# Second layer's gate products on DVE, ScalarE's copies before its gate exponentials, and the last columns by token tile

### What does this kernel compute?

```
# two layers of the first block (x: 256 tokens, ctx: 256 tokens, D = 2048)
sh_l, sc_l, g_l = split(silu(c) @ w_mod[l] + b_mod[l], 3)
sh_c, sc_c, g_c = split(silu(c_ctx) @ w_mod[l] + b_mod[l], 3)
hl, hc = xl * (1 + sc_l) + sh_l, xc * (1 + sc_c) + sh_c
parts = hl @ w_in[l]                   # conv, attention, pool inputs and gates
out = concat([y_conv, y_attn, y_pool]) @ w_out[l]
xl = layernorm(ALPHA * xl + g_l * out_l)          # in layer 0 the same for xc
# second block, 256 tokens: attention, then
x = x + square(relu(rms_norm(x) @ w_up)) @ w_down
return rms_norm(x)
```

### What does the change do?

The weights of the last 16 modulation units (80 to 95, the second layer's gates) are multiplied by DVE, one unit before each unit of the first layer's output product, and summed over partitions by 16 one-column products on TensorE. The other 48 products stand beside the units 12 to 59. From unit 60 on the units alternate between two banks. In layer 1's `cg` and `pg` slots ScalarE's attention copies and squares go ahead of the exponential. The last four down units are streamed and split twice, once for each token tile, and the first tile's scaling and output come before the second's.

```diff
-TURNS = 12
+TURNS = 11
+GATED = 80
-WEIGHTS = W_MLP + 4 * 32
+WEIGHTS = W_MLP + 4 * 32 + 4
-PAIRED = 14
-PAIRS = 74
+PAIRED = 12
+PAIRS = 60
...
+        gate_acc = [work[:, 0, :], work[:, 1, :], a_t[:, 0, :], se[:, :]]
+        gate_sums = gemm_bank[0][:, 0:KT]
...
 # ScalarE, slot
                 take(unit, gain)
+                if chain:
+                    chain()
...
 # ScalarE, layer_in
+                    early = l == 1 and kind in ("cg", "pg")
...
-                    slot(unit, gate=gate, wide=wide, after=after,
+                    slot(unit, gate=gate, wide=wide, after=after, chain=chain if early else None,
...
 # ScalarE, the end
+                for m in range(18):
+                    split_ahead(Unit(down, 0, 16, m))
+                    if m in (4, 8, 12):
+                        square_tokens(m // 4 - 1, 0)
+                        own.inc(square_tokens(m // 4 - 1, 1), square_done, m // 4)
+                    if m == 15:
+                        own.inc(square_tokens(3, 0), square_done, 4)
+                act.wait_ge(weighed, 1)
+                scale_out(0, range(4), 0)
+                own.inc(square_tokens(3, 1), square_done, 5)
+            act.wait_ge(weighed, 2)
+            scale_out(1, range(2), 1)
...
 # DVE
+            def gate_products(k):
+
+                place, group, q = mod_place(GATED + k), k // 4, k % 4
+                dve.wait_ge(raw_full[place % RAW_SLOTS], 16 * (place // RAW_SLOTS + 1))
+                for j in range(4):
+                    w = raw[:, place % RAW_SLOTS, WIDE * j:WIDE * (j + 1)]
+                    c = cond_x[:, 4 * q + j, 2 * (SHARE - 1):2 * SHARE - 1]
+                    if q + j == 0:
+                        last = dve.tensor_scalar(gate_acc[group], w, c, None, ALU.mult)
+                    else:
+                        own.wait_own()
+                        last = stt_i(gate_acc[group], w, c, gate_acc[group], ALU.mult, ALU.add)
+                    if j < 3:
+                        own.inc_own(last)
+                own.inc(last, gate_used, k + 1)
...
+                    if l == 0:
+                        gate_products(k)
                     slot(Unit([W_OUT0, W_OUT1][l] + k), residual(l, k, k % 2, k // 2 + 1), before, after)
...
-                        later_modulation(TURNS - 1)
+                        dve.wait_ge(gate_sum, 1)
+                        gates_at = VEC_COLS["b_mod"] + GATED
+                        own.inc(stt_i(mod[:, GATED:MODS, 0], gate_sums, float(D), vec[:, gates_at:gates_at + KT],
+                                      ALU.mult, ALU.add), mod_done, TURNS + 1)
...
 # TensorE, means
                 pe.matmul(sumsq_at[l], mean_w[:], total_sq[:, 0:t], start=True, stop=False)
+                if l == 0:
+                    pe.wait_ge(gate_used, KT)
+                    pe.wait_ge(z_full, Unit(W_OUT0 + 14).taken + 1)
+                    for m in range(KT):
+                        ins = pe.matmul(gate_sums[:, m:m + 1], gate_acc[m // 4][:, P * (m % 4):P * (m % 4 + 1)], mean_w[:, 0:1],
+                                        start=True, stop=True)
+                    ins.then_inc(gate_sum, 1)
                 pe.wait_ge(cen_done, 16 * l + KT)
...
-                halfway = mod_beside(unit.fixed) if unit.fixed < PAIRS else None
-                product(unit, "wide", 1, wide_tile, halfway)
+                product(unit, "wide", 1, wide_tile)
...
-            for u in range(MODS - 4, MODS):
-                mod_product(u, 1)
...
 # TensorE, the last down product
+                for m in range(20):
+                    if m % 4 == 0 and m < 16:
+                        pe.wait_ge(down_used, 4 * c + m // 4 + 1)
+                    tokens_of = range(2) if m < 12 else range(m // 4 - 3, m // 4 - 2)
+                    by_tokens(c, Unit(down, 0, 16, m), m % 4, min(m // 4, 3) % 2, tokens_of)
```

More of the change, by code:

```diff
@@ L68, in mod_place @@
         return u + u // 4
-    return 2 * u - 18 if u < 92 else u + 78
+    return 2 * u - (20 if u < GATED else 19)
 def weight_place(n):
@@ L75, in weight_place @@
         return 5 * n + 4
-    if n < PAIRED:
-        return n + 32
-    return 2 * n + 19 if n < PAIRS else n + 92 if n < AHEAD else n + MODS
+    return n + 32 if n < PAIRED else 2 * n + (21 if n < PAIRS else 20) if n < W_IN1 else n + MODS
 def mods_before(turn):
@@ L338, in two_blocks @@
         gemm_bank, att = banks[0:2], banks[2:8]
-        def product_bank(unit):
-            return att[5] if unit.fixed == PAIRS + 1 else gemm_bank[unit.bank]
-        v_banks = [[att[2:6], [*att[0:2], gemm_bank[1], att[2]]], [[*att[3:6], gemm_bank[0]], att[0:4]]]
+        v_banks = [[att[2:6], [*att[0:2], gemm_bank[1], att[2]]], [[*att[3:6], gemm_bank[1]], att[0:4]]]
+        gate_acc = [work[:, 0, :], work[:, 1, :], a_t[:, 0, :], se[:, :]]
+        gate_sums = gemm_bank[0][:, 0:KT]
         mean_at = [att[1][:, :], att[2][:, 0:TOK]]
@@ L353, in two_blocks @@
         mod_mm = sem("mod_mm")
+        gate_used = sem("gate_used")
+        gate_sum = sem("gate_sum")
         modz_full = sem("modz_full")
@@ L416, in two_blocks @@
         f_cum = sem("f_cum")
-        out_full = [sem(f"out_full{t}") for t in range(2)]
+        out_full = [sem(f"out_full{t}") for t in range(3)]
         turned = sem("turned")
@@ L463, in _ @@
             weight_at = {weight_place(n): n for n in range(AHEAD)}
-            for place in range(PLACES):
+            for place in range(PLACES + RAW_SLOTS):
                 before = place - RAW_SLOTS
-                if before in mod_at:
+                if before in mod_at and mod_at[before] >= GATED:
+                    sp.wait_ge(gate_used, mod_at[before] - GATED + 1)
+                elif before in mod_at:
                     sp.wait_ge(mod_mm, mod_at[before] + 1)
@@ L470, in _ @@
                 load(place, place % RAW_SLOTS)
-            for n in range(RAW_SLOTS):
-                sp.wait_ge(mod_mm, MODS - RAW_SLOTS + n + 1)
-                load(PLACES + n, (PLACES + n) % RAW_SLOTS)
             with sp.Fori(0, (WEIGHTS - AHEAD - RAW_SLOTS - 2) // RAW_SLOTS) as i:
@@ L480, in _ @@
                 load(MODS + WEIGHTS - 2 + n, (PLACES + n) % RAW_SLOTS)
-            for n in range(4):
-                for t in range(2):
-                    sp.wait_ge(out_full[t], n + 1)
+            for t in range(2):
+                for n in range(4):
+                    if t == 0:
+                        sp.wait_ge(out_full[0], n + 1)
+                    else:
+                        sp.wait_ge(out_full[1 + n // 2], n % 2 + 1)
                     sp.dma_start(out[:, t, WIDE * n:WIDE * (n + 1)].rearrange("p (a f) -> p a f", a=2),
@@ L569, in _ @@
             mixers(1)
[L570 to L573, removed]
+            for t in range(2):
+                one_mean, one_rstd = token_mean[:, t:t + 1], token_rstd[:, t:t + 1]
+                pool.wait_ge(token_var, t + 1)
+                own.inc_own(pool.tensor_scalar(one_mean, one_mean, 1.0 / D, RMS_EPS, ALU.mult, ALU.add))
+                own.wait_own()
+                own.inc(pool.tensor_tensor(one_rstd, one_mean, power[:, 0:1], ALU.pow), token_done, t + 1)
         @block.scalar
@@ L596, in take @@
                 if unit.fixed == PAIRS + 1:
-                    act.wait_ge(mod_done, TURNS - 1)
+                    act.wait_ge(mod_done, TURNS)
                 elif not unit.early(V_UNITS[0] + 1):
                     act.wait_ge(z_used, unit.taken + 1 - unit.back)
-                source = product_bank(unit)
+                source = gemm_bank[unit.bank]
                 if gain is None:
@@ L645, in values, with slot @@
                 take_v(1, 1, range(4), 2 * first + 16)
-            def slot(unit, gate=None, wide=True, after=None, last=False, gain=None, between=None, late=False):
+            def slot(unit, gate=None, wide=True, after=None, last=False, gain=None, between=None, late=False, chain=None):
                 if not (last or between and late):
@@ L741, in layer_in, with chain @@
                         gate = 16 * l + 4 * p + gate
[L743 to L746, removed]
+                    early = l == 1 and kind in ("cg", "pg")
+                    def chain():
+                        if kind in ("cu", "cg"):
                             n = 3 if l == 0 else 2
@@ L763, in after @@
                             own.inc(squares, ss_full, 8 * l + head + 1)
+                    def after():
+                        if kind == "ag":
+                            softmax(tiles(l, h), range(n_tiles))
+                        elif not early:
+                            chain()
                         if l == 0 and p == 3 and s in (8, 10):
@@ L771, in after @@
                                 late_tile(k)
-                    if l == 0 and unit.fixed > PAIRED and (unit.fixed - PAIRED) % 16 == 15:
+                    if l == 0 and (unit.fixed - PAIRED) % 16 == 15:
                         take_mod(8 + (unit.fixed - PAIRED) // 16, 1, 1)
@@ L822, in layer_out @@
```

(99 more changed lines are left out.)

### Where does the old version spend its time?

The page is one execution under the profiler, slowest core; times in us unless marked ns, Lnnn a source line. Parts: engine busy times, 40 slices in busy tenths (PEclk is TensorE's granted clock), DMA queues, the critical chain, the costliest instruction groups (busy, mean ns, idle before and its releaser), DMA issues.

```text
span 2980.6 us, 41444 instructions
## 1 busy us (share of the span) xinstructions
PE 2914.7 (98%) x15374; PEld 2391.0 (80%) x15374; DVE 1814.0 (61%) x2929; ACT 1303.0 (44%) x1991; POOL 99.1 (3%) x156
## 2 busy tenths in 40 slices
PE   7999999999999899999999999999999999999998
PEld 5777777777777688888787888888888888888886
DVE  2355544544644627777785577778877556465564
ACT  2333232323422624445456454445656445354453
POOL 0000000101000001111000000000000000000000
PEclk8999999999999999999999999999999999999999
DMA  9843434343455323344453544544555555555553
GB/s 374 335 166 153 170 142 162 150 171 141 180 191 203 134 99 129 141 144 148 145 190 115 184 174 156 174 165 166 187 183 197 193 188 183 198 184 196 187 193 127
DMA packets 76147, 523.19 MB, mean 176 GB/s; under 512 B 8800, under 2 KB 11360, under 8 KB 13920
## 3 DMA queue, kind: packets, MB, share of 16 engines
q1 hardware_dynamic: 71872, 509.64, 46.7%
q0 software_dynamic: 2688, 8.91, 0.8%
q10 hardware_dynamic: 1440, 2.60, 0.2%
HBM read 519.02 MB, written 2.10 MB: 175 GB/s over the span
## 4 chain that ended last, share of the span: by engine, by line
PE 90%; DVE 5%; DMA 2%; ACT 2%; issue 1%; DVEq 0%; POOLq 0%; ACTq 0%; POOL 0%
PE bank L1780 24%; PE bank L1783 12%; PE bank L1770 9%; PE bank L1772 9%; PE bank L1771 9%; PE bank L2124 4%; PE bank L2122 4%; PE bank L2123 4%; PE bank L1804 3%; PE bank L1806 2%; PE bank L1805 2%; PE bank L1817 2%; DMA raw<-stream 2%; DVE w_lo L1070 2%; PE bank L1924 1%; PE bank L1959 1%
## 5 line engine op out<-in xcount | busy, mean ns | idle before, releaser
L1070 DVE TENSOR_TENSOR w_lo<-raw,w_hi 128x1024 fp32r<-128x1024 f32 x776 | 938.8, 1225 | 696.1 <-ACT w_hi L589 694.6
L589 ACT ACTIVATE w_hi<-raw 128x1024 fp32r<-128x1024 f32 x776 | 814.8, 1056 | 793.3 <-DMA raw<-stream 362.7
L1770 PE MATMUL bank<-x,w_hi 128*128 128x512 f32 x1120 | 442.2, 395 | 1.5 <-DVE x L1129 0.8
L1771 PE MATMUL bank<-x,w_hi 128*128 128x512 f32 x1120 | 436.3, 390 | 0.0
L1772 PE MATMUL bank<-x,w_lo 128*128 128x512 f32 x1120 | 436.2, 389 | 0.0
L602 ACT ACTIVATE z<-bank 128x512 f32<-128x512 f32 x256 | 153.1, 598 | 421.8 <-PE bank L1783 271.8
L1780 PE MATMUL bank<-xs,w_hi 128*128 128x512 f32 x1184 | 304.8, 397 | 0.8 <-DVE xs L1129 0.8
L1770 PEld LDWEIGHTS bank<-x,w_hi 128*128 128x128 f32 x1120 | 210.2, 188 | 83.0 <-issue 39.2
L1780 PE MATMUL bank<-mlp_x,w_hi 128*128 128x512 f32 x1024 | 257.1, 393 | 0.0
L1772 PEld LDWEIGHTS bank<-x,w_lo 128*128 128x128 f32 x1120 | 210.2, 188 | 44.7
L1780 PEld LDWEIGHTS bank<-xs,w_hi 128*128 128x128 f32 x1184 | 213.0, 189 | 41.0 <-DVE xs L1129 2.3
(11 more groups left out here) (293 smaller groups left out, 3507.3 us busy)
## 6 DMA issues: line engine op xcount, KB each, us to landing
raw<-stream SPq DMA_DIRECT2D x484, 1024.0 KB, 4.8
res<-tokens POOLq DMA_DIRECT2D x8, 512.0 KB, 8.9
work<-tokens POOLq DMA_DIRECT2D x16, 256.0 KB, 6.9
out<-res SPq DMA_DIRECT2D x8, 256.0 KB, 3.4
gain_sb<-final_gain ACTq DMA_DIRECT2D x1, 1024.0 KB, 7.0
table_sb<-tables ACTq DMA_DIRECT2D x1, 640.0 KB, 3.5
pool_sb<-pool_w POOLq DMA_DIRECT2D x8, 64.0 KB, 3.9
work<-lam_in ACTq DMA_DIRECT2D x1, 256.0 KB, 4.2
```

What stands on the lines that cost most here:

```text
L589: own.inc(act.activation(w_hi[:, 2 * unit.parity + g, :], raw[:, unit.slot, g * HALF:(g + 1) * HALF], ACT.Copy), hi_done, 2 * unit.number ...
L1070: own.inc(dve.tensor_tensor(w_lo[:, n, :], raw[:, unit.slot, g * HALF:(g + 1) * HALF], w_hi[:, n, :].bitcast(F32), ALU.subtract), lo_done, ...
L1770: pe.matmul(bank[:, :], hi, tile(k)[:, 0, :], start=k == 0, stop=False)
L1771: pe.matmul(bank[:, :], hi, tile(k)[:, 1, :], start=False, stop=False)
```

### How long did it take before?

| what | value |
|---|---|
| median of 3 runs | 2979.76 us (2979.49 to 2981.45) |
| profiled execution, its own time | 2982.28 us |
| its span | 2980.6 us |
| TensorE matmul, busy | 2914.7 us (98%) |
| TensorE weight load, busy | 2391.0 us (80%) |
| DVE, busy | 1814.0 us (61%) |
| ScalarE, busy | 1303.0 us (44%) |
| share of the chain that ended last: PE | 90% |
| HBM read, mean | 175 GB/s |
| modulation products beside units, L1817 | 512 matmuls, 67.8 us busy |

### What was predicted before the run?

TensorE, busy 98% of the span, was taken to bound the kernel nearly everywhere; 20 - 1.5 + 1.5 - 2.6 + 7 + 3 gave 27 us gained, so 2953 us, range 2945 to 2965.

### Faster or slower?

About level: a run takes 0.38% less time than it did.

The changed kernel takes 2970.31 us in the median (2965.94 to 2973.51, 7 runs) beside 2979.8 us (2979.25 to 2981.68, 7 runs): a ratio of 0.9962, 95% interval 0.9953 to 0.9971. It is 9.5 us faster, where 27 us were forecast. The time lies above the stated range.

A forecast was written before the change was run, and what follows sets the result against it.

The forecast's parts named there:

- the output stage: Layer 0, units 60 to 73: each loses the modulation product before it, fourteen times some 1.4 us, 20 us gained.
- the end: After 2967.84 us, the kernel's last stretch: one tile and four transfers left instead of eight, about 3 us gained.
- Layer 1: Second layer: ScalarE's transposed copies, moved ahead of the exponential, come in time for TensorE, which waited 8.3 us; 7 us gained.
- The gap between the layers: Sixteen one-column products before the mean's last matmul take some 3.3 us against 0.72 us idle; 2.6 us lost.
- Fewer collections: One collection of 0.95 us and the one inside the second layer's value products go; 1.5 us gained.
- Units 12 and 13: Early in the run: each gains a modulation product, which partly fills an existing wait; 1.5 us lost.
- The way to the other side: DVE's accumulations delay sixteen units some 2.5 us each, late exponentials undo layer 1's gain: 2987 us; chance of slower 0.02.

### Why was the prediction wrong in size?

The kernel became 9.5 us faster, and 27 us were forecast. The gain came from the output stage (17.4 us in the traces) and the end (4.1 us). The forecast failed where it gave 7 us to layer 1, which gained nothing, and where its sum had no term for a copy that the shift of the pairing moved behind four softmax tiles (6.1 to 6.5 us lost).

**The output stage: right, with one term mis-sized.** The step said: 14 modulation products go, at 1.4 us each, 20 us. The stage gained 17.4 us: a unit went from 12.10 to 10.88 us, so a product was worth 1.22 us. The 1.47 us had been read from one place where 0.32 us of idle time stood behind the product. That DVE's work fits beside was right: it takes 3.12 us a unit, and TensorE steps on every 10.88 us from unit 63 on. This is the main cause of the measured gain, and it needs two things at once, which the prediction only touched. With one bank and no products the step was 12.11 us and the kernel took 2985.8 us; with two banks and a product of the old shape put back it was 12.10 us and 2985.8 us. Before the change the product (885.59 us, 1.07 us long) ran in just the time in which ScalarE copied the one bank (885.70 us, 0.84 us). The Trainium skill says, on the page "Perfetto Trace Analysis", section "Matmuls", that independent groups should rotate through different banks so that the copy of one overlaps the next; the one-bank run agrees, with 1.23 us a unit.

**Unit 27: missed, the largest loss.** The sum had nothing for the shift of the pairing by two units. It moved the end of the first turn of sixteen products from unit 29 to unit 27, and ScalarE's copy of the sums then stands behind the four softmax tiles of unit 26. TensorE waited 3.5 us for it, its clock then was at 1.2 GHz for 6.8 us, and the unit took 19.5 us, where 12.1 us and 0.95 us for the collection were due. With the copy behind the first tile alone, the unit took 13.4 us and the kernel 2965.3 us, 5.0 us less. The loss is 6.1 to 6.5 us.

**Layer 1: wrong.** The step said: TensorE waited 8.3 us for ScalarE's copies; ahead of the exponential they are in time, 7 us gained. The slots gained nothing. First, the 8.3 us were counted twice: that view adds the records of weight load and of matmul, 4.6 and 3.7 us for the same four waits. Second, the wait was only moved: TensorE stands up to 1.7 us instead of 0.6 us at the output transposes, since the scaling of the output stands behind the gate's sum, reciprocal and products in DVE's order, and DVE came to it at the same time whichever way. With the order alone undone the kernel took 2971.2 us, 0.9 us more, within the spread, and the transposes came at the same time. The 2.1 us that the two traces differ by at the layer's end are the clock's.

**The gap between the layers: right in size, but the clock was missed.** The step said: sixteen one-column products ahead of the mean's last matmul, 3.3 us, delay it by 2.6 us. (Eight records in 0.95 us give 3.8 us for 32, not 3.3.) Where the clock fell only behind the products, in the trace with the old product put back, they took 3.5 us and the delay was 2.6 us (5.21 instead of 2.60 us), and the gap was 18.3 us instead of 15.5 us. In the changed kernel's trace the clock fell to 1.2 GHz at their end: the delay was 3.1 us (5.72 us), the next pair of matmuls took 1.85 us instead of 0.96 us, and the gap grew by 4.5 us (15.54 to 20.02 us). Over the five kernels with the products in this place it was 18.3 to 20.6 us. With the products behind the mean it is 15.6 us, and the kernel took 2968.0 us, 2.3 us less.

**Fewer collections: counted once too often.** The step gave 1.5 us for two collections less. Only the one in the value products fell away: the trace before has 96 records of the collection, eight for each, and the one after has 88. That one took 0.8 us (1033.40 to 1034.21 us). Between unit 74 and the first `k` unit of layer 1, where the longer gap cost 4.5 us, the changed kernel's trace so lost 3.0 us; the rest of the difference is not taken apart here.

**Units 12 and 13, and the end: about right.** 1.4 us lost where 1.5 us were forecast; 4.1 us gained at the end where 3 us were forecast, from 13.2 to 9.1 us.

**The start of the run: not foreseen, and open.** Up to unit 7 both programs are the same on TensorE, yet the changed kernel's trace is 3.9 us behind there. The first matmul of unit 12 came at 154.3 to 161.4 us in the six traces that share the changed start (the kernel before: 154.6 us, and about 1.0 us of the change's own product stands ahead of it). Two things go with it: in the first 160 us TensorE's matmuls waited 9.2 to 11.8 us for the streamed weights, longest in the latest trace, and in the two latest, the changed kernel's among them, the clock was at 1.2 GHz for 3.4 us from 125.2 and from 128.2 us on, where it was whole in the others. What brings this about is open. The spread is about as large as that of the changed kernel's times, 7.6 us. Why the kernel before spreads less (2.4 us in 7 runs, 4.3 us in 13 others) was not tried.

Together: 17.4 for the stage, 4.1 for the end and 2.1 for the clock gained, and 6.4, 3.0, 1.4 and 3.9 us lost, or 8.9 us in the traces; 9.5 us in the medians. The 2.1 and the 3.9 us are differences of two single traces, so that the sum meets the medians this closely is in part luck.

The way to the other side, DVE holding up each of the sixteen units by 2.5 us, did not come about. Its price was also added up wrongly: 40 us lost and the 7 us of layer 1 gone, against the other terms of the sum, make about 2999 us and not 2987.

### What carries over to other kernels?

Work that costs an engine its own time may stand exactly where the engine would wait in any case; taking it out pays only together with the wait, here a second bank. Where a period's phase is shifted, look at what each of its ends now stands behind on the in-order engines: a shift by two units put a copy behind four softmax tiles and cost 6 us. And before a wait is counted as a gain, ask whether the next wait of the same chain ends on the same engine, and whether a view counts one wait once for the load and once for the matmul.

### What did the runs show of the hardware?

- TensorE's clock fell although it was not idle. In the changed kernel it fell to 1.2 GHz at 992.2 us and stayed there for 20.5 us, after 3 us in which TensorE did nothing but one-column fp32 products, whose records fill the time (busy 5.70 of 5.70 us in the first window below), and before it paused for 10.5 us. Windows of the changed kernel, with the granted clock as a share of 2.4 GHz behind the engines' times:
```profile
987.50:993.20 5.70, 5.70 (x37) 4.73 (x36) 2.51 (x3) 2.42 (x4) 0.00 (x0) 0.91 0.71 266
993.20:997.00 3.80, 3.79 (x5) 1.18 (x5) 0.00 (x0) 1.66 (x2) 0.00 (x0) 0.50 0.56 237
```
  In all five kernels with these products ahead of the mean's last matmuls it fell 2.3 to 4.8 us after the first of them and before the pause; with the products behind the mean it fell 0.8 us into the pause, and in the kernel before, which has none, also only in the pause.

  The Trainium skill, page "TensorE: Matmul & The Clock Gate", section "What's actually happening", says that a monitor sets the clock by how busy the array has been recently. The trace agrees for the pause that followed; that the fall came ahead of the pause, under products whose records fill the time, is what was unexpected. Why was not tried.
- A wait of 3.5 us in the middle of a unit was followed by 6.8 us at 1.2 GHz in all five kernels that had it, so it cost about twice its length.
- At the end of layer 1 the clock fell to 1.2 GHz for 3.4 us in some traces and not in others of kernels whose program is the same there, and that was worth 2.1 us. A difference of that size between two single traces is no effect of an edit until the clock of the stretch has been looked at.
- A wait for a bank to be copied out is listed as "issue" (0.98 us a unit with one bank), and not under the engine that copies.
